# One output unit moved into the pair loop of the NSA attention, tile by tile

## The diff under test

Scores of items after number 7 all go to banks 6 and 7, and wait until the item before has been read. That leaves banks 0 and 1 to the first output unit from item 7 on, and its tiles 0 to 4 run in turns 7, 9, 11, 13 and 15, between the scores and the transposes. The second output unit takes banks 6 and 7 when the last item has been read; its tiles 0 to 4 take the places around the last transposes and values that the first unit's had, and tiles 5 to 7 of both units follow. The second unit's weights are split in the loop: on ScalarE in turns 0 and 1, on VectorE in turns 5 and 8. The third unit's split takes the place at the loop's end that the second's had, and the first quarter of the evictions behind the loop no longer splits a unit.

```diff
+        NSA_SINGLE = 7
...
-            def pair_attention(name, src, beside, begun=0, behind=None):
+            def pair_attention(name, src, beside, begun=0, behind=None, single=None):
...
                     if not out:
-                        pe.wait_ge(a["s_taken"], N - 1)
+                        pe.wait_ge(a["s_taken"], N - 1 if single is None else single)
                         out["unit"], out["made"] = start_unit("AA")
...
+                second = {}
+
+                def second_part(tiles):
+                    if not second:
+                        pe.wait_ge(a["s_taken"], N)
+                        second["unit"], second["made"] = unit(cnt, "DD", PAIR_S[1])
+                        begin(second["unit"])
+                        for _, p, _ in second["made"]:
+                            start_product("D", p)
+                    for k in tiles:
+                        for j, (bank, p, (ready, _)) in enumerate(second["made"]):
+                            last = fm_tile(ps[:, bank, 0:S], second["unit"] % SLOTS, j * KD + k, src[k], k == 0, k == KD - 1)
+                            if k == KD - 1:
+                                last.then_inc(ready, 1)
+
                 wait(pe, taken["A"], cnt.n["A"])
                 for i in range(N + 3):
                     if begun <= i < N:
+                        alone = single is not None and i > single
                         if i >= 2:
-                            pe.wait_ge(a["s_taken"], i - 1)
-                        pair_scores(name, i, PAIR_S[i % 2])
+                            pe.wait_ge(a["s_taken"], i if alone else i - 1)
+                        pair_scores(name, i, PAIR_S[1] if alone else PAIR_S[i % 2])
                     beside(i)
+                    if single is not None and single <= i < N and (i - single) % 2 == 0:
+                        out_part(((i - single) // 2,))
                     if i == N:
-                        out_part(range(0, 3))
+                        (out_part if single is None else second_part)(range(0, 3))
...
                     if i == N + 1:
-                        out_part(range(3, 5))
+                        (out_part if single is None else second_part)(range(3, 5))
...
                 out_part(range(5, KD))
+                if single is not None:
+                    second_part(range(5, KD))
...
-                pair_attention(f"nsa{j}", a, beside, 2, behind)
-                out_units(a, None, begun=1)
+                pair_attention(f"nsa{j}", a, beside, 2, behind, NSA_SINGLE)
+                out_units(a, None, begun=2)
...
-            def mixer_ends(gain, first="D"):
+            def mixer_ends(gain, first="D", split_from=0):
...
-                    ahead(u)
+                    if i >= split_from:
+                        ahead(u)
...
                 def beside(i):
                     if i == 0:
+                        split_half(late_unit + 2, 0)
                         act.wait_ge(s["cmp_shifted"], j + 1)
...
                 def behind(i):
                     if i == 1:
+                        split_half(late_unit + 2, 1)
                         window_values(1)
...
                     if len(ITEMS[f"nsa{j}"]) <= i < len(ITEMS[f"nsa{j}"]) + 2:
-                        split_half(late_unit + 2, i - len(ITEMS[f"nsa{j}"]))
+                        split_half(late_unit + 3, i - len(ITEMS[f"nsa{j}"]))
...
-                mixer_ends(col("norm_ffn", 3 * j * KD, KD), "A")
+                mixer_ends(col("norm_ffn", 3 * j * KD, KD), "A", 1)
...
-            def mixer_ends(gain, first="D"):
+            def mixer_ends(gain, first="D", split_from=0, banks=None):
...
-                    u, made = next_unit(2 * ring)
+                    u, made = unit(cnt, 2 * ring, banks if i == 1 else None)
...
-                    ahead(u)
+                    if i >= split_from:
+                        ahead(u)
...
-                        pair_reduce(name, i, PAIR_S[i % 2], bias)
+                        pair_reduce(name, i, PAIR_S[1] if single is not None and i > single else PAIR_S[i % 2], bias)
...
                 def beside(i):
+                    if i in (5, 8):
+                        split_half(u + 2, (5, 8).index(i))
                     if i != 1:
                         return
...
-                pair_attention(f"nsa{j}", u + 2, beside, begun=1)
-                mixer_ends(col("norm_ffn", 3 * j * KD, KD), "A")
+                pair_attention(f"nsa{j}", u + 3, beside, begun=1, single=NSA_SINGLE)
+                mixer_ends(col("norm_ffn", 3 * j * KD, KD), "A", 1, PAIR_S[1])
```

More of the change, by code:

```diff
@@ L2481, in pair_low, with pair_attention @@
                 minus(a_lo[:, t, LAT], ps[:, banks[t % 2], 0:S], a_hi[:, t, LAT]).then_inc(att[name]["o_ready"], 1)
-            def pair_attention(name, out_unit, beside=None, bias=False, begun=0):
+            def pair_attention(name, out_unit, beside=None, bias=False, begun=0, single=None):
                 items = ITEMS[name]
```

## The program it belongs to

```python
def nsa_mixer(h, w_in, w_out, ...):
    ...
    s_cmp = jnp.einsum('bsgrd,bcgd->bgrsc', q, kc)
    p_cmp = masked_softmax(s_cmp, cmp_mask)
    o_cmp = jnp.einsum('bgrsc,bcgd->bsgrd', p_cmp.astype(vc.dtype), vc)
    ...
    o = (gates[:, :, 0, :, :, None] * o_cmp + gates[:, :, 1, :, :, None] * o_slc
         + gates[:, :, 2, :, :, None] * o_win).astype(h.dtype)
    return o.reshape(B_, S_, NSA_HEADS * dh) @ w_out
```

## The kernel as it stood

| what | us |
| --- | --- |
| time, median of 3 runs (lowest, highest) | 2232.1 (2231.25, 2232.91) |
| the profiled execution's own time | 2231.84 |
| its span in the profile | 2230.0 |
| TensorE busy in the span | 2191.7 (98%) |
| VectorE busy | 1783.8 (80%) |
| ScalarE busy | 1165.2 (52%) |
| TensorE's wait for the normalised probabilities (line 2475), whole program | 9.2 in 17 waits |
| one half unit's high part on ScalarE (line 1393), mean | 1.025 |
| one half unit's low part on VectorE (line 2065), mean | 1.148 |

### Profiler output for the unedited kernel

One profiled execution on the slowest core, in us unless ns is written; L12 is line 12 of the kernel. 1 busy time (PEld: TensorE's weight loads), 2 busy tenths in 40 slices (PEclk: granted clock), 3 DMA queues, 4 the chain that ended last, 5 costly groups with the idle time before them and its releaser, 6 DMA issues.

```text
span 2230.0 us, 37876 instructions
## 1 busy us (share of the span) xinstructions
PE 2191.7 (98%) x15228; PEld 1961.8 (88%) x15228; DVE 1783.8 (80%) x3504; ACT 1165.2 (52%) x2044; POOL 0.2 (0%) x4
## 2 busy tenths in 40 slices
PE   7999999999999999999999999999999999999998
PEld 7888889898889988997988987898888889979998
DVE  7889978689887898888898866577877876478898
ACT  4776556565544655458655544444212136476543
POOL 0000000000000000000000000000000000000000
PEclk9999999999999999999999999999999999999999
DMA  7326665466565566651666532014554523334663
GB/s 251 138 77 236 221 209 191 165 217 236 196 201 188 204 235 197 225 197 39 225 235 197 174 114 76 7 70 160 170 173 158 170 80 104 138 106 152 213 233 121
DMA packets 70158, 373.57 MB, mean 168 GB/s; under 512 B 7392, under 2 KB 16736, under 8 KB 37984
## 3 DMA queue, kind: packets, MB, share of 16 engines
q1 hardware_dynamic: 61472, 361.52, 47.4%
q10 hardware_dynamic: 8512, 9.63, 1.4%
HBM read 369.03 MB, written 1.05 MB: 166 GB/s over the span
## 4 chain that ended last, share of the span: by engine, by line
PE 89%; DVE 7%; ACT 2%; DMA 1%; issue 1%; DVEq 0%; ACTq 0%
PE ps L498 86%; DVE w_lo L2065 1%; DVE hid_f L2453 1%; PE ps L842 1%; DVE hid_f L2475 1%; PE ps L779 1%; DMA w_raw<-weights 1%; PE ps L826 1%; ACT w_hi L1387 0%; DVE X L2196 0%; PE ps L767 0%; DVE X L2343 0%; DVE a_both L2065 0%; ACT p_ring L1525 0%; DMA sm<-small 0%
## 5 line engine op out<-in xcount | busy, mean ns | idle before, releaser
L498 PE MATMUL ps<-a_both,w_hi 128*128 128x256 f32 (+1 forms) x4864 | 1057.0, 328 | 14.6 <-DVE a_both L2127 10.6
L498 PEld LDWEIGHTS ps<-a_both,w_hi 128*128 128x128 f32 x4864 | 808.1, 190 | 88.0 <-issue 13.0
L2065 DVE TENSOR_TENSOR w_lo<-w_raw,w_hi 128x1024 fp32r<-128x1024 f32 (+1 forms) x632 | 708.5, 1148 | 97.0 <-ACT w_hi L1387 79.2
L498 PE MATMUL ps<-a_both,w_lo 128*128 128x256 f32 (+1 forms) x3136 | 714.6, 292 | 0.0
L1387 ACT CAST w_hi<-w_raw 128x1024 fp32r<-128x1024 f32 (+2 forms) x436 | 402.9, 973 | 330.3 <-DMA w_raw<-weights 329.1
L498 PEld LDWEIGHTS ps<-a_both,w_lo 128*128 128x128 f32 x3136 | 521.3, 191 | 24.1
L498 PE MATMUL ps<-hid_both,w_hi 128*128 128x512 f32 (+2 forms) x2216 | 527.9, 348 | 1.1 <-DVE w_lo L2065 0.6
L498 PEld LDWEIGHTS ps<-hid_both,w_hi 128*128 128x128 f32 x2216 | 382.0, 189 | 53.9 <-issue 5.7
L498 PE MATMUL ps<-hid_both,w_lo 128*128 128x256 f32 (+2 forms) x1460 | 340.5, 305 | 0.0
L498 PEld LDWEIGHTS ps<-hid_both,w_lo 128*128 128x128 f32 x1460 | 236.5, 190 | 16.9
L1393 ACT CAST w_hi<-w_raw 128x1024 fp32r<-128x1024 f32 (+1 forms) x196 | 200.9, 1025 | 1.7 <-DMA w_raw<-weights 1.3
(11 more groups left out here) (235 smaller groups left out, 1895.8 us busy)
## 6 DMA issues: line engine op xcount, KB each, us to landing
w_raw<-weights SPq DMA_DIRECT2D x250, 1024.0 KB, 4.8
pe_sb<-weights SPq DMA_DIRECT2D x96, 512.0 KB, 5.6
w_raw<-weights SPq DMA_DIRECT2D x64, 704.0 KB, 4.0
pe_sb<-na_bias ACTq DMA_DIRECT2D x32, 128.0 KB, 2.2
X<-x_t SPq DMA_DIRECT2D x2, 512.0 KB, 7.1
X<-c_rows ACTq DMA_DIRECT2D x2, 512.0 KB, 4.2
qk<-qk ACTq DMA_DIRECT2D x4, 256.0 KB, 6.8
qk<-ctx_t ACTq DMA_DIRECT2D x1, 1024.0 KB, 5.9
```

The source lines that it names most:

```text
L498: return nc.tensor.matmul(out, stationary, moving, start=start, stop=stop)
L2065: return v.tensor_tensor(out, a, b.bitcast(F32), ALU.subtract)
```

## Timing with the edit

About level: a run takes 0.15% more time than it did.

The changed kernel takes 2235.02 us (median of 20 runs, 2232.93 to 2241.44), the kernel before 2232.22 us (median of 20): a ratio of 1.0015, 95% interval [1.0008, 1.0022]. It is slower, by some 3 us. Repeated later beside the kernel before it took 2235.61 against 2232.09 us, ratio 1.0016 [1.0007, 1.0025].

The account below looks back on a forecast made before the run. It took VectorE and ScalarE as all but full in the loop, TensorE as idler there but setting the tail; per stage 3.6 - 2.4 - 0.75 - 0.4 came to about nothing against 2232.1 us, so 2231.5 us, range 2228.0 to 2235.0.

Parts of the forecast that it names:

- Five tiles out of the tail save 3.6 us a stage: Behind the loop: five output tiles leave the tail, which is TensorE's own time, saving 3.6 us in each NSA stage.
- Two subtractions of 1.23 us in the full loop cost 2.4 us: VectorE at items 5 and 8: the second unit's weight subtractions, formerly in its idle time, lengthen the loop by 2.4 us.
- Two casts on ScalarE cost 0.6 to 0.9 us: Ahead of the third item's exponentials: two 1.05 us casts, partly filling ScalarE's holes, cost 0.6 to 0.9 us.
- A tile takes 0.72 us and fits a hole of 0.77 us: TensorE between odd scores and transposes: 0.77 us are free, six matmuls take 0.72 us, so a tile fits almost exactly.
- the 0.2 to 0.6 us for the scores in one pair of banks: In the loop: scores run while VectorE normalises, TensorE nearly full; 0.05 to 0.15 us a period, 0.2 to 0.6 in all.
- 3.6 - 2.4 - 0.75 - 0.4, about nothing per stage: Each NSA stage: tail gain less subtractions, casts and bank pair is about nothing, leaving the kernel within a few us of 2232.1.
- VectorE's wait for scores, 0.5 us on each of nine items: Late loop items, single bank pair: some 4 us lost a stage, ending near 2240 us; slower by over 0.2% given 0.08.

## Looking back

### Why the prediction was wrong

The main cause of the measured loss is what became of the output projection behind the loop. In both NSA stages its third unit starts 0.8 us later than it could, as TensorE waits there until VectorE has taken the second unit's sums, and a second wait of 0.9 us, at the fourth unit, lies hidden behind this one. The kernel before has neither. In the traces the changed kernel falls behind by 0.66 us in the second stage and 1.24 us in the first, 1.9 us in all; ahead of the third unit it was 0.2 us in front in the one and 0.2 us behind in the other, so on balance the 1.9 us arise from there on. With the two waits taken away (the third unit not waiting for the second's sums, the fourth in banks that are free by then), and all else of the change left as it is, the kernel took 2232.50 us against 2235.61 us for the changed kernel and 2232.10 us for the kernel before, ratio 0.9999 [0.9990, 1.0008] to the latter.

How the 3.1 us between those two kernels divide is less clear. The traces show 1.1 us directly: 0.9 to 1.0 us a stage less at its end, 0.4 us of that lost again at the next norm's sums. Runs of the same mean granted clock lie 1.6 us apart at 0.997 and 2.1 us at 0.998. The rest goes with executions in which TensorE's granted clock dropped, more of them with the changed kernel, for a reason that the runs do not show. The drops alone do not make the loss: at a mean clock of 0.998 the changed kernel's median was 2234.31 us (9 runs) and that of the kernel before 2231.66 us (18 runs).

The forecast was 2231.5 us, in a range of 2228.0 to 2235.0, with a gain in the tail (the transposes and values that follow the last scores, with the output tiles around them) and a loss in the loop that cancel. Point by point:

- **Five tiles out of the tail save 3.6 us a stage: right.** From the transposes of the last item to the end of the second output unit the changed kernel makes up 3.37 + 0.24 = 3.61 us.
- **Two subtractions of 1.23 us in the full loop cost 2.4 us: right in kind, a little large.** With these splits but no tiles in the loop, the second stage became 2.05 us longer, 1.03 us at the first and 1.06 us at the second.
- **Two casts on ScalarE cost 0.6 to 0.9 us: too large.** They cost 0.47 us in the first stage (0.39 of it at the third item) and nothing in the second, where ScalarE had stood idle for longer ahead of the exponentials.
- **A tile takes 0.72 us and fits a hole of 0.77 us: wrong, and with it the 0.2 to 0.6 us for the scores in one pair of banks.** 0.72 us is the price of six matmuls in the middle of a long run of such matmuls. Between scores and transposes they cost 0.29 us more, about 1.0 us, and no longer fit: the period of two items went from 5.31 to 5.74 us, TensorE was busy for 5.61 of these, and a stage lost 1.3 us beyond the splits. The pair of banks costs nothing by itself: with it but without tiles the period stayed at 5.31 us. With the tile, 0.21 of the 5.74 us are a gap ahead of the odd scores, which wait there until VectorE has read the even ones out of the same banks (from the values' start to the scores 137.26 - 136.25 = 1.01 us, 0.80 where nothing is waited for); TensorE's own work is the other 5.53 us, already above 5.31. So about half of the 0.43 us a period is TensorE's own and half the wait at the banks; no run has the tiles without the single pair. The same tiles cut in two halves made the period 5.88 us, with no wait in it.
- **The step that failed: the sum ended with the loop and the tail.** It said "3.6 - 2.4 - 0.75 - 0.4, about nothing per stage". These are the tail's gain, the subtractions, the casts and the pair of banks. As measured in the second stage they make 3.61 - 2.05 - 0.0 - 1.32 = 0.24 us to the good, close to that; in the first the casts turn it into 0.2 us lost. That the sum came out so well is partly luck: the tile in the loop cost 0.9 us more than the forecast had for it, the subtractions and casts 0.6 to 1.1 us less. Missing was a term behind loop and tail, put at nothing without a word; it measured 0.9 us in the second stage and 1.0 us in the first. In the kernel before, a unit finishes its first product ahead of its second by the 24 matmuls of the latter, 24 x 0.12 = 2.88 us, and VectorE takes the sums of the first meanwhile. The second unit now runs tile by tile as the first did, both its products end together, and the third unit stands 0.8 us for VectorE, by a count of evictions (sums taken out of the banks) although it writes other banks. When that wait alone was taken away the kernel took 2234.94 us, the 0.8 us were gone at the third unit and 0.9 us stood at the fourth, since a second one lay just behind it: the first unit keeps its slot of weights until the tail ends, the fourth unit's weights land late (ScalarE waits 0.56 us for them), VectorE splits them before it takes the third unit's sums, and the fourth unit waits for that.
- **The way in which it could end slower was named as VectorE's wait for scores, 0.5 us on each of nine items, near 2240 us.** In the trace VectorE waits 0.43 us for scores on every second item. It is the 0.43 us a period from above, seen from VectorE, which has the same 5.17 us to do in a longer period.

### What to carry to other kernels

Follow a moved piece of work to the next user of everything it holds: its banks, its count of evictions and its slot of weights, and not only to the place it left. Price a short run of matmuls from a place where it already stands between other kinds of matmul, not from the middle of a long run. Work that fills a latency chain is not saved by moving it: with the tiles in the loop and nothing in their place, TensorE stood 2.6 us in the tail, a stage was 1.25 us slower, and the kernel took 2234.17 us.

### What the runs showed of the hardware

In this loop a short run of 128-row matmuls between 64-row ones cost TensorE 0.29 us beside its matmuls, 0.09 to 0.10 us at each of three places. In the changed kernel the scores ahead of a tile last 0.86 instead of 0.76 us, the first three matmuls of the tile take 138.58 - 138.12 = 0.46 us instead of 0.36, and the last one starts 0.21 us before the transposes instead of 0.12. With each tile cut into two runs of three matmuls it was paid twice: each run made scores to transposes 1.41 us, 0.29 more than 0.76 and 0.36. The Trainium skill, page "TensorEngine Tiling (Array Packing)", section Key Properties, says that a change of the tiling mode drains TensorE; the trace agrees in that time is lost on both sides of the run, though it shows no drain as such, and 0.29 us is the price of going there and back here.

TensorE's granted clock fell for some microseconds in stretches where TensorE was busy for all of the time: to 0.50, which is the lower of its two levels, 1.2 GHz, from 90 to 95 us in one execution of the changed kernel, and to a mean of 0.83 from 995 to 1005 us in another. It fell in a stretch with idle time too: to a mean of 0.83 from 110 to 120 us, with TensorE busy for 8.19 of 10 us, in the kernel with the early splits and no tiles in the loop. It was not seen only with the change: 9 of 27 runs of the kernel before had a mean clock of 0.997 or less. Why the changed kernel had more of them, 10 of 11 in the repeated run, stays open.
